# Adding the forget bias to the sampled streams' scores as a fifth step of 32x32 tiles, and one key transposition moved earlier

### What does this kernel compute?

```python
def _fox_attend(q, k, v, cq, ck, qpos, kpos):
    scores = jnp.einsum('bthd,bshd->bhts', q, k).astype(jnp.float32) * SCALE
    scores = scores + jnp.moveaxis(cq, 1, 2)[..., :, None] - jnp.moveaxis(ck, 1, 2)[..., None, :]
    mask = kpos[None, :] <= qpos[:, None]
    p = jax.nn.softmax(jnp.where(mask, scores, NEG_INF), axis=-1)
    return jnp.einsum('bhts,bshd->bthd', p.astype(v.dtype), v)
...
def _mixer_c_sample(h, pos, c_k, c_v, c_logf, w_in, b_f, w_out):
    ...
    q, k, v, logf = _c_project(h, w_in, b_f)
    logf_all = jnp.concatenate([c_logf.astype(jnp.float32), logf], axis=1)
    c_all = jnp.cumsum(logf_all, axis=1)
    k_all = jnp.concatenate([c_k, k], axis=1)
    v_all = jnp.concatenate([c_v, v], axis=1)
    kpos = jnp.concatenate([jnp.arange(past, dtype=jnp.int32), pos])
    o = _fox_attend(q, k_all, v_all, c_all[:, past:], c_all, pos, kpos)
```

### Which lines change?

Three things change in `joint_attention`. In `score_keys` the four 32x128 matmuls that began each accumulation with the bias become sixteen 32x32 matmuls that come as a fifth step after the four steps over the keys. In `score_new` the 32x128 select matmul becomes four 32x32 ones after the four steps, and the 128x128 matmul that adds the mask `later` comes last instead of first. Both of these are in jc only. In `ahead`, used by jb and jc, one key transposition moves into slot 2, slot 3 keeps two of them (the next two), and slot 4 has two instead of three.

```diff
-    ahead = {7: range(0, 6), 3: range(6, 8), 4: range(8, 11), 5: range(11, 15), 6: range(15, 16)}
+    ahead = {7: range(0, 6), 2: range(6, 7), 3: range(7, 9), 4: range(9, 11), 5: range(11, 15), 6: range(15, 16)}
...
                 banks = [ring_slot(("sk", u, 0)), ring_slot(("sk", u, 1)), s_ps[:, 0], s_ps[:, 1]]
-                if not diff:
-                    for a in range(4):
-                        rows_a = slice(Q * a, Q * a + Q)
-                        pe.matmul(banks[a], select[rows_a], bias[rows_a, u % 2, 0:bank], start=True, stop=False,
-                                  skip_group_check=True, tile_position=(Q * a, 0))
-                for step in range(4):
+                n_steps = 4 if diff else 5
+                for step in range(n_steps):
                     for c in range(4):
                         for a in range(4):
                             rows_a, hb = slice(Q * a, Q * a + Q), 4 * c + step
-                            weights = q_blocks[rows_a, hb // 2, hb % 2]
-                            moving = kc[rows_a, u % 2, 0:parts * per, Q * hb:Q * hb + Q]
+                            if step < 4:
+                                weights = q_blocks[rows_a, hb // 2, hb % 2]
+                                moving = kc[rows_a, u % 2, 0:parts * per, Q * hb:Q * hb + Q]
+                            else:
+                                weights = select[rows_a, Q * c:Q * c + Q]
+                                moving = bias[rows_a, u % 2, 0:bank].rearrange("p (t r) -> p t r", r=Q)
                             last = pe.matmul(banks[a][Q * c:Q * c + Q].rearrange("p (t r) -> p t r", r=Q), weights, moving,
-                                             start=(diff and step == 0), stop=(step == 3), skip_group_check=True,
+                                             start=(step == 0), stop=(step == n_steps - 1), skip_group_check=True,
                                              tile_position=(Q * a, Q * c))
-                            if step == 3 and c == 3:
+                            if step == n_steps - 1 and c == 3:
                                 last.then_inc(turn_done if a < 2 else s_done, 1)
...
                 slot = ring_slot(("sn", u))
-                if not diff:
-                    pe.matmul(slot[:, 0:FRAMES], ident[:], later[:], start=True, stop=False, skip_group_check=True)
-                    pe.matmul(slot[:, 0:FRAMES], select[Q:2 * Q], bias[Q:2 * Q, u % 2, bank:], start=False, stop=False,
-                              skip_group_check=True, tile_position=(Q, 0))
-                for step in range(4):
+                for step in range(4 if diff else 5):
                     for c in range(4):
                         hb = 4 * c + step
-                        last = pe.matmul(slot[Q * c:Q * c + Q, 0:FRAMES], q_blocks[Q:2 * Q, hb // 2, hb % 2],
-                                         ktn[:, Q * hb:Q * hb + FRAMES], start=(diff and step == 0), stop=(step == 3),
-                                         skip_group_check=True, tile_position=(Q, Q * c))
+                        if step < 4:
+                            weights, moving = q_blocks[Q:2 * Q, hb // 2, hb % 2], ktn[:, Q * hb:Q * hb + FRAMES]
+                        else:
+                            weights, moving = select[Q:2 * Q, Q * c:Q * c + Q], bias[Q:2 * Q, u % 2, bank:]
+                        last = pe.matmul(slot[Q * c:Q * c + Q, 0:FRAMES], weights, moving, start=(step == 0),
+                                         stop=(diff and step == 3), skip_group_check=True, tile_position=(Q, Q * c))
+                if not diff:
+                    last = pe.matmul(slot[:, 0:FRAMES], ident[:], later[:], start=False, stop=True, skip_group_check=True)
                 last.then_inc(turn_done, 1)
```

### Where does the old version spend its time?

One profiled execution on the slowest core, in us unless ns is written; L12 is line 12 of the kernel. 1 busy time (PEld: TensorE's weight loads), 2 busy tenths in 40 slices (PEclk: granted clock), 3 DMA queues, 4 the chain that ended last, 5 costly groups with the idle time before them and its releaser, 6 DMA issues. The chain is left out here.

```text
span 3594.3 us, 62088 instructions
## 1 busy us (share of the span) xinstructions
PE 3327.7 (93%) x24520; PEld 2908.6 (81%) x24520; DVE 1598.0 (44%) x2913; ACT 1124.3 (31%) x2343; POOL 254.9 (7%) x338
## 2 busy tenths in 40 slices
PE   7997699798999999998799889999798999999997
PEld 7886477587999999997689866767577999999996
DVE  5427477463333333335331167777543333333334
ACT  4215355443212112112322155556433211121111
POOL 2310000032000000003000000000022000000003
PEclk9998799899999999999899999999999999999999
DMA  5436499533111111112554399999543111111112
GB/s 172 125 125 189 148 373 333 178 138 117 35 35 58 35 47 35 35 47 71 153 167 145 104 348 357 341 335 342 197 172 117 35 35 48 45 47 35 35 38 97
DMA packets 398381, 493.16 MB, mean 137 GB/s; under 512 B 68464, under 2 KB 250256, under 8 KB 398032
## 3 DMA queue, kind: packets, MB, share of 16 engines
q1 hardware_dynamic: 398176, 490.35, 41.2%
HBM read 407.10 MB, written 84.10 MB: 137 GB/s over the span
## 5 line engine op out<-in xcount | busy, mean ns | idle before, releaser
L2561 DVE TENSOR_TENSOR f_gated<-f_gated,f_up 128x384 f32<-128x384 f32 x132 | 73.1, 554 | 734.9 <-ACT f_gated L2491 734.9
L2585 DVE TENSOR_TENSOR f_y<-f_y,f_down 128x512 f32<-128x512 f32 x396 | 269.7, 687 | 229.4 <-PE f_down L2680 229.3
L2667 PE MATMUL f_gate<-m_ht_hi,f_w_hi 128*128 128x384 f32 x1056 | 355.0, 336 | 12.1 <-DVE f_w_lo L2612 12.1
L2667 PE MATMUL f_gate<-m_ht_lo,f_w_hi 128*128 128x384 f32 x1056 | 354.4, 336 | 0.0
L2667 PE MATMUL f_gate<-m_ht_hi,f_w_lo 128*128 128x384 f32 x1056 | 354.4, 336 | 0.0
L2667 PE MATMUL f_up<-m_ht_hi,f_w_lo 128*128 128x384 f32 x1056 | 352.7, 334 | 0.0
L2667 PE MATMUL f_up<-m_ht_hi,f_w_hi 128*128 128x384 f32 x1056 | 352.7, 334 | 0.0
L2667 PE MATMUL f_up<-m_ht_lo,f_w_hi 128*128 128x384 f32 x1056 | 352.7, 334 | 0.0
L2680 PE MATMUL f_down<-f_wo_hi,f_act_hi 128*128 128x512 f32 x792 | 313.4, 396 | 10.6 <-DVE f_y L2585 9.3
L2680 PE MATMUL f_down<-f_wo_hi,f_act_lo 128*128 128x512 f32 x792 | 309.9, 391 | 0.0
L2680 PE MATMUL f_down<-f_wo_lo,f_act_hi 128*128 128x512 f32 x792 | 309.6, 391 | 0.0
(11 more groups left out here) (404 smaller groups left out, 6756.6 us busy)
## 6 DMA issues: line engine op xcount, KB each, us to landing
jc_kc<-in_cache_c_k SPq DMA_DIRECT2D x64, 1024.0 KB, 11.1
jc_vc<-in_cache_c_v SPq DMA_DIRECT2D x64, 1024.0 KB, 10.3
jb_kc<-in_cache_b_k SPq DMA_DIRECT2D x32, 1024.0 KB, 11.7
jb_vc<-in_cache_b_v SPq DMA_DIRECT2D x32, 1024.0 KB, 8.6
m_raw<-in_w_ffn_in SPq DMA_DIRECT2D x44, 512.0 KB
f_raw<-in_w_ffn_in SPq DMA_DIRECT2D x44, 512.0 KB
f_raw_o<-in_w_ffn_out SPq DMA_DIRECT2D x22, 1024.0 KB, 6.2
m_raw<-x SPq DMA_DIRECT2D x18, 512.0 KB, 4.1
```

The source lines that it names most:

```text
L2561: dve.tensor_tensor(prod[:, b], silu[:, b], up[:, q, 0:gw], ALU.mult).then_inc(prod_done, 1)
L2585: dve.tensor_tensor(part, part, down[:, half, :], ALU.add).then_inc(added, 1)
L2667: last = pe.matmul(acc[:, q, 0:gw], a[:, s, k, u, :], b[:, k, token], start=(k == 0 and j == 0), stop=(k == KT - 1 and j == 2))
```

### What were the times without the change?

| | us |
|---|---|
| median of 3 runs (lowest, highest) | 3596.04 (3595.51, 3606.34) |
| the profiled execution's own time | 3596.04 |
| its span in the profile | 3594.3 |
| PE busy | 3327.7 (93%) |
| PE weight loads busy | 2908.6 (81%) |
| DVE busy | 1598.0 (44%) |
| ACT busy | 1124.3 (31%) |
| jc key transpositions, L1828 on DVE | 256 of 706 ns, 180.8 in all |
| jc stretch 2155 to 2185: PE, DVE, ACT busy of 30.00 | 29.14, 22.38, 18.12 |

### Did it help?

Change in run time: +0.68%.

The changed kernel took 3624.5 us (median of 5 runs, 3622.24 to 3626.77) against 3596.04 us before: a ratio of 1.0068, with a 95% interval of 1.0057 to 1.0080, so about 24 us slower. The forecast had been 3598 us, at most 3607 us.

The account below looks back on a forecast made before the run. The prediction took TensorE to set the pace where the change acts. Its terms, +1.2 - 4.6 + 1.5 + 4.5 = +2.6 us, gave about 3598.5 us; it expected 3598 us, range 3588 to 3607 us.

Parts of the forecast that it names:

- TensorE sets the pace, so its own queue counts almost in full: In jc, TensorE is busy 29.14 of 30 us, so what shortens its own queue counts almost in full.
- The fifth step costs what the wide matmuls cost: Cached keys: a fifth step of sixteen 32x32 matmuls, 18.6 us, against 18.0 us of select matmuls; both halves together +1.2 us.
- The new frames' scores save 4.6 us: New frames' scores: wide select matmuls go, 6.5 us, a fifth step comes, 1.85 us; -4.6 us over 16 units.
- the mask's matmul only moves: New frames' scores: the mask's matmul only moves, with no term of its own in the sum.
- The moved transposition adds up to 0.65 us to the wait of slot 3; jb pays 4.5 us, jc 1.5 us: VectorE's queue, slot 3: up to 0.65 us more wait; jb +4.5 us in 7 units, jc +1.5 us in 15.
- The strongest way to the slower side: jc's slot 4 wait moves along instead of shrinking, as ScalarE's inputs come late: 8 us more, 3607 us; slower 0.13.
- The possible gain from one switch of tile width less: Accumulators' 128-wide to 32-wide switch falls away twice a unit: 9.6 us back if 0.3 us each, 3589 us; faster 0.11.

### Why the forecast missed: TensorE ran out of instructions

**The main cause.** The kernel became 24 us slower (3596.04 to 3624.5 us) because TensorE's instructions came too late. The change puts sixteen matmuls where four stood in a dense stretch of the program, the block of scores over the cached keys. Each matmul is two weight loads and two passes in the trace, so 12 more matmuls are 48 more instructions a unit: 320 in 5.45 us without a gap, where 272 stood in 5.46 us. In the forgetting attention's stage (jc) ten of 16 such blocks then have a gap instead of five, and they take 110.4 us together instead of 96.3 us: +14.1 us of the 23.4 us by which the profiled span grew. Each of the gaps that the profile puts down to "issue" ends 1.2 to 1.6 us after a 16 KB fetch of TensorE's instructions has ended. Three runs carry this. With the four wide matmuls of before merely cut into sixteen, the same arithmetic at the same place, the kernel took 3614.16 us, and the gaps fell in the same nine units as with the fifth step of 32x32 matmuls over the keys alone (3610.11 us). With the four wide matmuls moved to the end, at an unchanged count, it took 3601.78 us and had four gaps. With the whole change and a quarter of the cache loads, the excess of the jc key blocks over blocks without a gap fell from 23.3 to 6.8 us, in one execution: the fetches run beside loads that fill the DMA engines (share 0.92, and 0.44 with a quarter of the loads).

**A follow-on cost: the clock.** Around the end of three of the five gaps of more than 2 us in jc the granted clock fell from 1.0 to 0.5 (2.4 to 1.2 GHz) for 3.4 us each, and the key matmuls behind the first of them took 1.06 us instead of 0.62 us. Before, the clock stayed at 1.0 from 2100 to 2580 us. Work at half the clock for 3.4 us loses at most 1.7 us, so this is an estimate of at most 5.1 us of the loss, part of it inside the 14.1 us.

The Trainium skill, page "Runtime: NRT & Kernel Launch", section "Instruction fetch mechanics", says that a sequencer fetches its program in blocks of 16 KiB, or 256 instructions, over its own DMA queue. The traces agree: 2.31 MB in 141 packets is 16.4 KB each, the jc stage has one packet for 256 records of TensorE, and the 768 more instructions of the key part brought 141 - 138 = 3 packets. The section also says that the cost of crossing a block is mostly hidden. In the jc stage after, 49 of 63 fetches do pass without such a gap of more than 0.25 us, but the other 14 have gaps of up to 2.6 us, 18.9 us together. The measurement decides.

**"TensorE sets the pace, so its own queue counts almost in full."** Right as far as it went, and it is why the gaps cost their full length. But the sum counted only how long the matmuls occupy the array. It had no term for how fast their instructions arrive, and that is the step that failed: it stood at nothing and cost +14.1 us in the key blocks alone. The trace of before had shown the sign: five key blocks of 6.87 to 7.66 us beside eleven of 5.46 us, and waits named "issue" inside them (4.6 and 0.5 us).

**"The fifth step costs what the wide matmuls cost" (+1.2 us forecast).** Right where no gap falls: 5.45 us a block after, 5.46 us before. With its gaps the part alone measured 3610.11 us, +12 us by the ratio.

**"The new frames' scores save 4.6 us."** The sign was right, the size was not. From the transposition ahead of these matmuls to the one behind them a typical unit fell by 0.21 us in the matmuls but rose by 0.09 us ahead of them, and the stretch behind them fell by 0.02 us: 0.14 us in all, 2.2 us in 16 units. Group busy times had promised twice that. That the mask's matmul only moves was not quite so either: its group takes 6.5 us at the end, 4.9 us at the start. Beyond it, two gaps for instructions, 2.4 and 2.2 us, appeared at and behind these matmuls, so the part was a loss: both matmul parts without the moved transposition took 3618.42 us, the key part alone 3610.11 us.

**"The moved transposition adds up to 0.65 us to the wait of slot 3; jb pays 4.5 us, jc 1.5 us."** Right in its mechanism and in jb; jc paid nothing. With the transposition moved alone the kernel took 3600.19 us, +5 us. In jb the slot grew by 0.59 us in seven units, 4.15 us. In jc the wait for VectorE grew from 5.6 to 14.2 us and the next wait, for ScalarE, shrank from 9.0 to 0.2 us: the growth came back whole, where the forecast had left 0.1 us a unit.

**The strongest way to the slower side.** It was named as jc's second wait moving along instead of shrinking, 3607 us. That did not happen. The loss came from a side that the forecast had no rival for. The possible gain from one switch of tile width less, 9.6 us, did not happen either: a key block without a gap fell by 0.02 us at most, and the new frames' stretch by 0.14 us.

**What stays open.** In the runs, which units get a gap went nearly with the count of instructions, which moves where the 16 KB blocks end: at equal counts the same nine units in two kernels, and ten of the same eleven in the whole change with and without the moved transposition. Why a given block end makes a gap and another does not was not worked out. No run put the same 48 instructions elsewhere in the unit, so that it is their place in the dense block, and not their number in the program, is argued and not shown. How few instructions a key block would need for no gap at all was not measured, nor how long a fetch waits before its packet starts. Of the 23.4 us, 14.1 us are jc's key blocks, 4.15 us slot 3 of the differential attention's stage (jb), 1.2 us jb's key blocks, and 3.2 us jc's new frames (5.4 us longer in the two units with the gaps, 2.2 us saved in all). Outside the two stages the kernel was 2.3 us shorter. The other 3 us are smaller gaps and the rest of the low clock, and were not followed one by one.

### What carries over to other kernels?

Count the instructions of a dense stretch as well as its array time: where small matmuls run side by side on tiles, cutting one into four costs nothing on the array (5.46 against 5.45 us a block here) and can still cost 12 to 16 us by late instructions when loads fill the DMA engines. Look in the trace for waits named "issue" and for identical blocks of unequal length before changing such a stretch, and put the instruction queue's packets beside them. A wait that grows in one slot can be given back whole in the next one if the engine waited for there is not delayed: jc gave back all of its 8.6 us, jb nothing.

### What did the runs show of the hardware that was not expected?

- A fetch of 16 KB of instructions held TensorE for up to 2.61 us in the middle of ready work, and the gap ended 1.2 to 1.6 us after the fetch packet had ended. The packet itself took 1.09 us in the median under full cache loads (DMA share 0.92) and 0.96 us under light ones (0.44). From the start of the packet to TensorE's next matmul behind a gap it was 2.3 to 2.6 us with the full loads and 2.2 to 2.4 us with the light ones. So most of what the loads cost lies ahead of the packet's start.
- Around the end of three of five gaps of more than 2 us the granted clock went from 1.0 to 0.5 for 3.4 us, and a 32x512 matmul on 32x32 tiles took 1.06 us instead of 0.62 us.
- Four 32x128 matmuls over 512 columns and sixteen 32x32 ones over the same columns take the same time, 5.46 against 5.45 us with the four key steps beside them, and sixteen 32x128 ones over 128 columns take 0.04 us more.
- Two kernels with different bias matmuls and the same count of instructions stalled in the same nine of 16 units.
